# First head of the gated DeltaNet: two weight tiles split ahead, gates before the taps, gate sums in three slots, one reduction moved into the loading loop

## What was changed

The list of events of head 0 has `gates` in slot 1 instead of 2 (there it stands ahead of the first tap, and so of every tap), and the one `gsum` step in slot 6 is cut into three, in slots 4, 5 and 6. ScalarE and VectorE split weight tiles 8 and 9 (those that head 1 begins with) directly behind the first loop, ahead of the norm's steps. The sum over the core's own squares (`xo_acc`) stands in VectorE's first loop, behind slice 3, instead of behind the loop.

```diff
--- before.py
+++ after.py
@@ -235,10 +235,10 @@
 
     out = [("raw", 0), ("raw", 1), ("gfs", 0), ("ev", 0)] if i == 0 else []
     for s in range(SLOTS):
-        if i == 0 and s == 2:
+        if i == 0 and s == 1:
             out.append(("gates", 0))
-        if i == 0 and s == 6:
-            out.append(("gsum", 0))
+        if i == 0 and s in (4, 5, 6):
+            out.append(("gsum", s - 4))
         if i == 0 and s == SLOTS - 1:
             out.append(("rsw", 0))
         fill = [("dn", (i + 1) * 2 * KD + e) for e in range(2 * KD) if FILL_SLOTS[e] == s] if i < H - 1 else []
@@ -639,22 +639,24 @@
                                         start=True, stop=True)
                     ins.then_inc(once("gates_tr")[0], 1)
                 elif kind == "gsum":
-                    pe.wait_ge(*once("g_done"))
-                    c0 = GT * 32
-                    for t in range(GT):
-                        for rows in half_rows:
-                            pe.matmul(ps[6][rows, c0 + t * H:c0 + (t + 1) * H], cst[rows, C_INCL + t * OWN:C_INCL + (t + 1) * OWN],
-                                      B["g"][rows, t, :], start=True, stop=True)
-                    c0 += GT * H
-                    for t in range(TILES):
-                        for rows in half_rows:
-                            pe.matmul(ps[6][rows, c0 + t * H:c0 + (t + 1) * H], cst[rows, C_AFTER + t * OWN:C_AFTER + (t + 1) * OWN],
-                                      B["g"][rows, t, :], start=True, stop=True)
-                    c0 += TILES * H
-                    for p in range(CORES):
-                        ins = pe.matmul(ps[6][:, c0 + p * H:c0 + (p + 1) * H], col(C_BOT if p % 2 else C_TOP),
-                                        B["g"][:, p // 2, :], start=True, stop=True)
-                    ins.then_inc(once("gsum_mm")[0], 1)
+                    if e == 0:
+                        pe.wait_ge(*once("g_done"))
+                    c0 = GT * 32 + (0, GT, GT + TILES)[e] * H
+                    if e == 0:
+                        for t in range(GT):
+                            for rows in half_rows:
+                                pe.matmul(ps[6][rows, c0 + t * H:c0 + (t + 1) * H], cst[rows, C_INCL + t * OWN:C_INCL + (t + 1) * OWN],
+                                          B["g"][rows, t, :], start=True, stop=True)
+                    elif e == 1:
+                        for t in range(TILES):
+                            for rows in half_rows:
+                                pe.matmul(ps[6][rows, c0 + t * H:c0 + (t + 1) * H], cst[rows, C_AFTER + t * OWN:C_AFTER + (t + 1) * OWN],
+                                          B["g"][rows, t, :], start=True, stop=True)
+                    else:
+                        for p in range(CORES):
+                            ins = pe.matmul(ps[6][:, c0 + p * H:c0 + (p + 1) * H], col(C_BOT if p % 2 else C_TOP),
+                                            B["g"][:, p // 2, :], start=True, stop=True)
+                        ins.then_inc(once("gsum_mm")[0], 1)
                 elif kind == "decay":
                     pe.wait_ge(S("cg"), i + 1)
                     if i > 0:
@@ -791,6 +793,7 @@
             if k >= 3:
                 act.wait_ge(S("x_acc"), k - 2)
             act.activation(x_sq[:, k % 2, :] if k else x_acc[:, :], x_raw[:, k, :], ACT.Square).then_inc(S("x_sq"), 1)
+        ahead(KD // 2 + 1)
         act.wait_ge(S("x_sum"), 1)
         act.wait_ge(*once("eps_done"))
         act.activation(B["rs_d"][:, 0:TD], ps[6][:, :], ACT.Ln, bias=eps[:, 0:1], scale=1.0 / D)
@@ -812,7 +815,7 @@
                     act.activation(B["beta"][:, :, :], B["sel"][:, :, 0, :], ACT.Exp, scale=-1.0).then_inc(S("gb"), 1)
                     after(act_own, act, act.activation(B["gl"][:, :, :], B["sel2"][:, :, 0, :], ACT.Exp, scale=-1.0))
                     act.activation(B["gl"][:, :, :], B["gl"][:, :, :], ACT.Ln, bias=1.0).then_inc(S("gb"), 1)
-                elif kind == "gsum":
+                elif kind == "gsum" and e == 2:
                     act.wait_ge(*once("gsum_mm"))
                     c0 = GT * 32
                     for dst, n in ((B["eg"], GT), (B["er"], TILES), (B["el"], CORES)):
@@ -914,8 +917,11 @@
             dve.scalar_tensor_tensor(xl[:, k, :], x_raw[:, k, :], gain(G_MIX, k), xh[:, k, :].bitcast(F32), ALU.mult, ALU.subtract)\
                 .then_inc(S("xl_done"), 1)
             ahead(k // 2)
-        dve.wait_ge(S("xo_sq"), 1)
-        dve.tensor_reduce(xo_acc[:, :], xo_raw[:, :, :].rearrange("p k n -> p n k"), AX.X, ALU.add).then_inc(once("xo_sum")[0], 1)
+            if k == 3:
+                dve.wait_ge(S("xo_sq"), 1)
+                dve.tensor_reduce(xo_acc[:, :], xo_raw[:, :, :].rearrange("p k n -> p n k"), AX.X, ALU.add)\
+                    .then_inc(once("xo_sum")[0], 1)
+        ahead(KD // 2 + 1)
         dve.wait_ge(S("rs_d"), 1)
         rs = B["rs_d"][:, 0:TD].rearrange("p (b n) -> p b n", b=CORES)
         rs_own = B["rs_d"][:, TD:TD + BW]
```

## The computation

```python
def rmsnorm(x, g):
    xf = x.astype(jnp.float32)
    y = xf * lax.rsqrt(jnp.mean(xf * xf, axis=-1, keepdims=True) + RMS_EPS)
    return (y * g.astype(jnp.float32)).astype(x.dtype)

# in reference(), D_MODEL = 2048, SEQ = 512, 8 DeltaNet heads of 128
n = rmsnorm(h, norm_mix_g[l])
proj = n @ w_in[l]
qkv_dn, z_dn, b_f, b_b, a_f, a_b, q_sw, k_sw, v_sw = split_proj(proj)
qkv_dn = short_conv(qkv_dn, conv_w[l])          # 5 taps, then SiLU
y_dn = bidir_gated_deltanet(...)                # g = -exp(a_log) * softplus(a + dt_bias)
                                                # beta = sigmoid(b); chunked scan over cumsum(g)
y_sw = window_gqa(q_sw, k_sw, v_sw, ...)
h = h + jnp.concatenate([y_dn, y_sw], axis=-1) @ w_out[l]
h = h + memory_cross_attn(...)
f = rmsnorm(h, norm_ffn_g[l])
h = h + (jax.nn.silu(f @ w_gate[l]) * (f @ w_up[l])) @ w_down[l]
return rmsnorm(h, norm_final_g)
```

## Where the time went without the edit

| | before |
|---|---|
| median of 3 runs | 1210.13 us (1163.82, 1212.63, 1210.13) |
| profiled execution, own time | 1174.06 us |
| span of that execution, slowest core (core 3) | 1172.3 us |
| spans of the 8 cores | 1152.4 to 1172.3 us |
| busy: TensorE / VectorE / ScalarE / GpSimd | 85% / 68% / 54% / 11% |
| granted TensorE clock, mean, die 0 / die 1 | 0.925 / 0.945 |
| TensorE busy in 0 to 20, 40 to 50, 50 to 60, 60 to 70 us | 1.58, 8.89, 6.82, 7.72 us |
| VectorE busy in the same stretches | 6.51, 10.00, 6.57, 5.53 us |

### Profiler output for the unedited kernel

How to read it: one execution, slowest core, us unless ns; L and a number is a source line. 1 busy time by engine, 2 the same in 40 slices (tenths; PEclk the granted TensorE clock), 3 DMA queues, 4 the chain that set the end, 5 groups by cost and what they waited for, 6 DMA issues and landing times.

```text
span 1172.3 us, 16539 instructions; the slowest of 8 cores (1152.4 to 1172.3 us)
## 1 busy us (share of the span) xinstructions
PE 1001.4 (85%) x6384; PEld 733.7 (63%) x6384; DVE 799.0 (68%) x1157; ACT 637.0 (54%) x899; POOL 127.8 (11%) x224
## 2 busy tenths in 40 slices
PE   3987999999999978889898987888888787988786
PEld 2676777777777756679777655555545554555453
DVE  5855564746557477854745874878897778777877
ACT  5452424334342436642345765777777667766666
POOL 4531111111111101020700000000000000000000
PEclk9989899999999988889987777989899889889989
DMA  8431212121122167862344998899999999999992
GB/s 247 156 82 55 70 53 82 55 69 55 55 82 61 41 204 219 255 195 91 94 127 122 312 314 272 244 319 332 326 319 335 325 327 328 321 333 325 333 324 97
DMA packets 66781, 233.08 MB, mean 199 GB/s; under 512 B 9296, under 2 KB 9552, under 8 KB 65488
## 3 DMA queue, kind: packets, MB, share of 16 engines
q1 hardware_dynamic: 66704, 232.03, 62.6%
HBM read 231.48 MB, written 0.52 MB: 198 GB/s over the span
## 4 chain that ended last, share of the span: by engine, by line
PE 42%; DVE 19%; DMA 17%; ACT 13%; issue 7%; SPq 1%; ACTq 0%; DVEq 0%
DVE w_lo L543 9%; ACT w_hi L536 7%; DMA w_more<-w_g 6%; PE ps L623 6%; PE ps L553 5%; PE ps L561 5%; DMA w_raw<-w_g 4%; PE ps L554 4%; PE ps L562 3%; PE ps L564 3%; PE ps L1492 3%; DMA w_raw<-w_qm 2%; DMA w_raw<-w_dn 2%; DVE kT L1015 2%; DMA w_raw<-w_down 1%
## 5 line engine op out<-in xcount | busy, mean ns | idle before, releaser
L543 DVE TENSOR_TENSOR w_lo<-w_raw,w_hi 128x1024 fp32r<-128x1024 f32 (+1 forms) x256 | 300.4, 1185 | 146.3 <-ACT w_hi L536 144.6
L536 ACT ACTIVATE w_hi<-w_raw 128x1024 fp32r<-128x1024 f32 (+1 forms) x256 | 255.3, 1003 | 118.2 <-PE ps L588 47.2
L543 DVE TENSOR_TENSOR w_lo<-w_more,w_hi 128x1024 fp32r<-128x1024 f32 x176 | 210.7, 1222 | 29.5 <-ACT w_hi L536 28.7
L536 ACT ACTIVATE w_hi<-w_more 128x1024 fp32r<-128x1024 f32 x176 | 185.3, 1059 | 47.7 <-PE ps L554 25.1
L553 PE MATMUL ps<-w_hi,np 128*128 128x512 f32 x368 | 173.4, 471 | 27.5 <-DVE w_lo L543 24.6
L554 PE MATMUL ps<-w_lo,np 128*128 128x512 f32 x368 | 154.2, 419 | 0.0
L561 PE MATMUL ps<-xhl,w_hi 128*128 128x512 f32 x256 | 119.5, 467 | 24.6 <-DVE w_lo L543 24.5
L553 PEld LDWEIGHTS ps<-w_hi,np 128*128 128x128 f32 x368 | 76.0, 207 | 98.5 <-DVE w_lo L543 72.7
L562 PE MATMUL ps<-xhl,w_hi 128*128 128x512 f32 x256 | 103.2, 403 | 0.0
L564 PE MATMUL ps<-xhl,w_lo 128*128 128x512 f32 x256 | 102.9, 402 | 0.0
L553 PE MATMUL ps<-w_hi,hp 128*128 128x512 f32 x176 | 79.1, 449 | 12.7 <-DVE w_lo L543 11.3
(11 more groups left out here) (343 smaller groups left out, 1755.3 us busy)
## 6 DMA issues: line engine op xcount, KB each, us to landing
w_more<-w_g SPq DMA_DIRECT2D x54, 512.0 KB, 17.4
w_more<-w_down SPq DMA_DIRECT2D x52, 512.0 KB, 15.4
w_raw<-w_dn SPq DMA_DIRECT2D x64, 384.0 KB, 3.3
w_more<-w_up SPq DMA_DIRECT2D x46, 512.0 KB, 19.2
w_raw<-w_up SPq DMA_DIRECT2D x42, 512.0 KB, 18.5
w_raw<-w_down SPq DMA_DIRECT2D x36, 512.0 KB, 16.5
w_raw<-w_g SPq DMA_DIRECT2D x34, 512.0 KB, 17.1
w_raw<-w_z SPq DMA_DIRECT2D x16, 512.0 KB, 4.8
```

What stands on the lines that cost most here:

```text
L536: act.activation(w_hi[:, n % R_W, 0:wide(n)], raw_tile(n), ACT.Copy).then_inc(S("hi_done"), 1)
L543: engine.tensor_tensor(w_lo[:, n % R_W, 0:wide(n)], raw_tile(n), w_hi[:, n % R_W, 0:wide(n)].bitcast(F32), ALU.subtract).then_inc(lo_done( ...
```

## Measured

Change in run time: -0.69%.

| | before | after |
|---|---|---|
| median | 1168.43 us of 20 runs (1163.82 to 1212.63) | 1160.8 us of 20 runs (1157.12 to 1201.65) |
| ratio after / before | | 0.9931, 95% interval 0.991 to 0.9952 |
| spans of the 8 cores, profiled execution | 1152.4 to 1172.3 us | 1144.7 to 1159.1 us |
| busy: TensorE / VectorE / ScalarE / GpSimd | 85 / 68 / 54 / 11% | 86 / 69 / 55 / 11% |

The change makes the kernel 0.69% faster, which is 8.1 us of 1168.43 (5.6 to 10.5 us by the interval). The 1210.13 us known before the prediction was the median of three runs of which two fell in a slower state of the chip; the later runs put it at 1168.43.

A forecast was written before the change was run, and what follows sets the result against it. VectorE was taken to bound the first loop, with TensorE nearly full at the taps. Terms -3.5 + 1.5 - 0.4 - 1 = -3.4 us gave 1206 us against a median of 1210.13, range 1157 to 1214.

The forecast's parts named there:

- the earlier end of the taps: Head 0's taps: gates lose their 3.19 us wait and leave the taps' way, so taps end some 3 us sooner.
- The stop behind the loop: Between first loop and head 1: TensorE starts at about 58.8 us instead of 62.3, at most 3.5 us less.
- The reduction in the saturated loop: VectorE's first loop: the added 2.11 us reduction may take up to 4 us, delaying 0.8 to 2.5, say 1.5 us.
- TensorE's wait for that reduction: Behind the first loop: 0.4 us that TensorE waited for the reduction is given back.
- The clock and the order of the gates: Head 0's gates and taps: 1 us more won, TensorE nearly full there, clock not dropping after a shorter stop.
- That wait of 3.19 us: Head 0's gates on VectorE: their wait for TensorE, claimed to be lost with the change.
- The gain lasts to the end: Behind this stage: progress releases every load, so the 3.4 us shift should last to the end, within clock spread.

## Review

### Why the direction was right and the size was not

The forecast was a gain of 3.4 us (0.3%). Measured were 8.1 us (0.69%, interval 0.48 to 0.90%), of which 6.5 us can be seen in the stage of head 0, the stretch from the end of VectorE's split of weight tile 7 to the first `Yt` row of head 0's solve. The main cause of the gain is that TensorE no longer stands still for 5.0 us between the first loop and head 1's first weight tile. With the early split alone the kernel took 0.994 of its time before, and the stage fell from 48.25 to 42.95 us. With the whole change in place and only a stop of 4.9 us put back, the stage went from 41.76 back to 46.5 to 49.7 us, and the ratio to the kernel before was 1.0031. The cause was named rightly.

What failed was the sum, in two terms above all. The reduction moved into the full loop was charged 1.5 us of delay and cost about 0.2. And the earlier end of the taps, together with the clock, was put at 1 us, since TensorE was said to be nearly full there; the traces show that on most cores VectorE's taps, and not TensorE, set the length of this stage. TensorE needs ScalarE's `el`, the exponentials of the gate sums, which comes 3.9 us after the last tap of head 0; wherever TensorE waited for it (five of eight cores before, seven of eight after), the first `Yt` row came 19.6 us after the last tap. On the other cores TensorE was late itself, by 0.4 to 2.2 us. The last tap was forecast to end some 3 us sooner. It ended 27.8 to 29.1 us behind the split of tile 7 before (median 28.55), and 22.15 after: 6.4 us sooner, and the stage's end moved by as much (6.5 us). In the terms of the forecast:

- **The stop behind the loop** was counted as 3.5 us won, since TensorE was taken to start when all of head 0's banks were read out, at 58.8 us. Its first piece of head 1 needs one of them only. In the trace after, it starts after 0.36 us of idle time and meets a second one of 0.25 us ahead of its second piece. Of the 5.0 us idle 4.4 are gone. With the split alone TensorE started head 1 6.5 us behind the split of tile 7 instead of 11.15, so 4.6 us sooner and not 3.5. What that is worth by itself shows against the kernel in which the stop was filled with matmuls without use, so that the clock didn't fall behind it: there the last tap ended at 26.35 us, and with the split alone at 23.35. So the stop without its effect on the clock was worth 3.0 us.

- **The reduction in the saturated loop** was charged 1.5 us, and cost about 0.2, which is less than the scatter: from the end of the split of tile 1 to that of tile 7 the median over the cores is 29.37 us before and 29.60 after, and 28.51 with the early split alone and 28.68 with the reduction moved as well (between kernels this stretch also varies by 1.2 us without any change in it, and from core to core by over 2 us). The rows of the profiled cores show it more closely. The loop's two-input rows on VectorE take 1.7 us beside GpSimd's sums and 0.75 us without them (two-input here: both tensors in SBUF). The reduction took 2.13 us in the window in which GpSimd was busy for 8.74 of 10 us, and 2.11 us behind the loop in a window with 1.07 us of GpSimd, so it isn't slowed at all. While it ran GpSimd went on with its sums, and of the rows behind it one took 1.17 us instead of 1.74 and one 0.95 us instead of 2.04. Those two win back 1.66 us of the 2.13, and the row that began at 32.41 us before began at 32.58. The Trainium skill, "SBUF — State Buffer", "Who interferes with whom", says that a VectorE instruction with two SBUF inputs contends with a GpSimd instruction that reads SBUF, and that `tensor_reduce` never does on trn2. The rows of this trace agree with both.

- **TensorE's wait for that reduction** ahead of the norm's sums was counted as 0.4 us, and that is its row on core 3 of before:

```profile
PE ps L600 <- DVE xo_acc L918: 0.4, 1, 0.4
```

With the reduction gone from there, the time from the last split of head 0's tiles to the end of the scaling went from 7.67 to 7.01 us, so 0.65 us were won.

- **The clock and the order of the gates** were put at 1 us together. With the stop filled by 20 matmuls without use, so that the wait stayed and the clock did not fall right behind it, the last tap ended at 26.35 us instead of 28.55: 2.2 us belong to the clock. As a later stretch of 3.4 us at 1.2 GHz took some 0.7 us back, the stage itself fell by 1.6 us, to 46.6 on seven of eight cores. Of the order, the gates ahead of the taps alone won 0.1 to 0.2 us: their wait for TensorE stayed at 3.0 to 3.2 us (3.2 and 3.3 before), and the taps behind them ended hardly sooner. That wait of 3.19 us, which the forecast counted with the new order, was gone with the early split alone, the gates in their old place. On top of the early split and the moved reduction, gates and sums were worth 0.5 us, 42.3 to 41.76. The sums in three slots were not run by themselves, so how the 0.5 us divides between them and the gates stays open.

Put together at the end of the last tap, 2.2 us for the clock, 3.0 for the stop itself, 0.7 for the moved reduction and 0.5 for the gates with their sums make up the 6.4 us. The terms are differences between kernels taken one after the other, so how 5.2 us divide between clock and stop holds for this order of steps.

"The gain lasts to the end" held for most of it. At the end of the scaling of the last DeltaNet head (VectorE's last `raw_q` row) the median core was 371.3 us behind the split of tile 7 before and 364.9 after, 6.4 us less, and the rest took 737.1 and 737.3 us. But with the early split alone six cores were at 363.3 to 367.0 us there, and with the whole change all eight at 362.3 to 366.9, so the last 1.2 us of the stage can't be told from the scatter there. The whole kernel's interval of 5.6 to 10.5 us holds 6.5; where the other 1.6 us would come from is not shown. The forecast of 1206 us rested on the median of three runs; the change against the kernel before is the fair reading of it.

The chain that ended last tells why more could not be had from this stage. Pieces of it on core 4 of the kernel after (start, length in us, what):

```profile
59.83 0.74 ACT w_hi L536
60.60 0.96 DVE w_lo L543
61.56 0.28 DVE gt L949
...
65.94 0.75 DVE kT L1021
66.70 1.03 DVE vT L1021
67.92 0.66 DVE kT L1021
...
73.39 0.64 ACT kT L847
```

Between 62 and 79 us the chain of the kernel before ran through TensorE's matmuls. Now it runs through VectorE's gates and taps, and then ScalarE, up to the `el` for which TensorE waits 0.8 us: TensorE has been relieved so far that the next engine sets the pace. On five of the eight cores of before TensorE waited 0.7 us for `el` too, so the taps already bounded the stage there; they were late because their gates waited for a TensorE that had stood still.

### What to carry to other kernels

When several engines walk one common list of steps, look for the operand that the fullest engine needs first behind a change of phase, and prepare it ahead of the barrier, in the idle time that the helpers spend waiting for the same barrier; here two splits, 1.8 us of VectorE and 1.7 us of ScalarE, were worth 5.3 us in the stage. Ask of each engine that the stop holds up what then ends the stage: here it was VectorE's taps, and a forecast that went by how full TensorE is fell short. A stop of the matmul engine can cost more than its length where the clock falls behind it, so price both: putting back 4.9 us cost 4.8 us on the best core and 7.9 on the worst. Before charging a moved instruction in full to a saturated engine, see whether it uses what slows its neighbours there: an instruction that doesn't contend can take the place of ones that do.

### What was not expected of the hardware

The same stop brought very different stretches at 1.2 GHz, in one execution and one kernel. With the stop of 4.9 us put back into the whole change, TensorE had 3.4 us at 1.2 GHz on three cores, 10.2 us on one and 13.7 us on two, and the stage took 46.5 to 47.4, 48.9 and 49.5 to 49.7 us on them: the clock moved this stage by 3.1 us while nothing of the program differed. Where the fall lay in the stop went with it. Four kernels had this stop of 4.9 or 5.0 us, on 28 cores with the full clock ahead of it. On 11 of them the clock fell close to the stop's end, from 0.6 us ahead of it to 0.3 us behind it, and the stretch that began there was 3.4 us. On the other 17 it fell 0.7 to 3.0 us ahead of the end, and the stretch was 6.8 to 13.7 us. In the worst case the clock stayed low through a window in which TensorE was busy for 9.54 of 10 us. The Trainium skill, "TensorE: Matmul & The Clock Gate", "What's actually happening", says that the throttled state is the default and that activity releases it. The fall behind an idle stretch agrees with the rows, while this busy window at 0.50 shows that the release can come late.

A stretch at 1.2 GHz also came without any long stop. With the early split and the moved reduction, but the old order of the gates, five of the six cores kept in the reading had one that began between 69 and 72 us, though TensorE had no idle time over 0.4 us between 50 us and there. Windows of core 0 of that kernel:

```profile
60.00:70.00 10.00, 10.00 (x93) 8.85 (x92) 8.45 (x27) 3.37 (x6) 2.47 (x4) 1.00 0.13 43
70.00:80.00 10.00, 9.79 (x55) 7.89 (x56) 5.29 (x16) 6.88 (x15) 2.45 (x3) 0.83 0.29 98
```

TensorE was busy throughout the window ahead of the fall. No run here shows why.
